# Second attention: the six weighings of a quad in one group, turned probabilities in six buffers

## What was changed

The six weighings of a quad stand in one group at the end of the round, behind the first two score tiles of the next quad. Between the three pairs of turns stand the `up` part (now behind the pair of turns) and one score tile (the third between the first two pairs, the fourth between the second and the third). The turned probabilities have six buffers instead of four; the two new ones lie in a region that the kernel uses before and after this attention for other tiles. The copies wait for the weighing six blocks back.

```diff
--- before.py
+++ after.py
@@ -244,7 +244,8 @@
         turn_b = [at(f"turn_b{n}", [P, ALL], F32, r_ya + 14 * KB + 3 * KB * n) for n in range(2)]
         prob_b = [at(f"prob_b{n}", [P, ALL], F32, b) for n, b in enumerate(
             [r_s + 3 * KB * i for i in range(6)] + [r_ya + 17 * KB, r_ya + 20 * KB])]
-        pT_b = [at(f"pT_b{n}", [P, S], F32, r_yb + 24 * KB + 2 * KB * n) for n in range(4)]
+        pT_b = [at(f"pT_b{n}", [P, S], F32, b) for n, b in enumerate(
+            [r_yb + 24 * KB + 2 * KB * i for i in range(4)] + [r_tmp, r_tmp + 2 * KB])]
         no_mask = at("no_mask", [P, 1], F32, r_s + 18 * KB)
         r_bc_b = [at(f"r_bc_b{n}", [P, 2, 2, B_V], F32, b) for n, b in enumerate([r_ya + 23 * KB, r_ya + 31 * KB])]
         o_gated_b = [at(f"o_gated_b{n}", [P, 2 * P], F32, r_h + 30 * KB + KB * n) for n in range(2)]
@@ -1126,9 +1127,9 @@
 
             def b_copy(c):
                 act.wait_ge(s_btr, c + 1)
-                if c >= 4:
-                    act.wait_ge(s_bpv, c - 3)
-                nc.scalar.activation(pT_b[c % 4][:, :], ps[:, 4 + c % 2, :], ACT.Copy).then_inc(s_bcp, 1)
+                if c >= B_KEYS:
+                    act.wait_ge(s_bpv, c - B_KEYS + 1)
+                nc.scalar.activation(pT_b[c % B_KEYS][:, :], ps[:, 4 + c % 2, :], ACT.Copy).then_inc(s_bcp, 1)
 
             def b_split(j):
                 act.wait_ge(s_bout, 2 * j + 2)
@@ -2596,7 +2597,7 @@
                 for half in range(2):
                     h = 2 * (x // 2) + half
                     last = mm(ps[half * B_V:(half + 1) * B_V, 6, 0:C], vb[:, b, h * B_V:(h + 1) * B_V],
-                              pT_b[c % 4][:, half * C:(half + 1) * C], start=(b == 0), stop=(b == B_KEYS - 1))
+                              pT_b[c % B_KEYS][:, half * C:(half + 1) * C], start=(b == 0), stop=(b == B_KEYS - 1))
                 last.then_inc(s_bpv, 1)
 
             def b_spread(x):
@@ -2611,23 +2612,19 @@
             b_scores(0, 1)
             for x in range(B_QUADS + 1):
                 for b in range(0, B_KEYS, 2):
-                    if x < B_QUADS - 2:
-                        up(x + 2, b // 2)
                     if x:
                         b_turn(x - 1, b)
                         b_turn(x - 1, b + 1)
-                    if b == 0 and x < B_QUADS:
-                        b_scores(x, 2)
-                        b_scores(x, 3)
-                    if x and b:
-                        b_weigh(x - 1, b - 2)
-                        b_weigh(x - 1, b - 1)
+                    if x < B_QUADS - 2:
+                        up(x + 2, b // 2)
+                    if b < 4 and x < B_QUADS:
+                        b_scores(x, 2 + b // 2)
                 if x < B_QUADS - 1:
                     b_scores(x + 1, 0)
                     b_scores(x + 1, 1)
                 if x:
-                    b_weigh(x - 1, B_KEYS - 2)
-                    b_weigh(x - 1, B_KEYS - 1)
+                    for b in range(B_KEYS):
+                        b_weigh(x - 1, b)
                     b_spread(x - 1)
             pe.wait_ge(s_bmax, 4 * B_QUADS)
             def f_turn(k):
```

## The computation

```python
def block(i):                                   # 128 queries
    s = (jnp.einsum('bqhd,bkhd->bhqk', qn_b, kn_all)
         + jnp.einsum('bqhr,bkr->bhqk', qr_b, kr_all)).astype(jnp.float32) * scale
    p = jax.nn.softmax(s, axis=-1).astype(dt)
    return jnp.einsum('bhqk,bkhd->bqhd', p, v_all)
...
y = (o * jax.nn.silu(g)) @ w_o
```

## Baseline

| what | value |
|---|---|
| time, median of 3 runs | 1574.75 us (1574.63 to 1576.04) |
| span of the profiled execution | 1578.2 us |
| TensorE (PE) busy over the span | 1515.5 us, 96% |
| VectorE (DVE), ScalarE (ACT) busy | 784.6 us (50%), 649.7 us (41%) |
| PE on the chain that ended last | 84% of the span |
| second attention, first score to last transpose | about 1299.6 to 1520.0 us |
| PE, DVE, ACT busy from 1388 to 1414 us (26 us) | 26.00, 11.79, 14.52 us |
| granted clock of PE in that stretch | 1.00 |
| one steady round of the loop | 14.04 us (turns at 1410.53 and at 1424.57 us) |
| idle PE ahead of the third `up` part of round 0 | 0.77 us, ended by DVE |

### Profiler output for the unedited kernel

How to read it: one execution, slowest core, us unless ns; L and a number is a source line. 1 busy time by engine, 2 the same in 40 slices (tenths; PEclk the granted TensorE clock), 3 DMA queues, 4 the chain that set the end, 5 groups by cost and what they waited for, 6 DMA issues and landing times.

```text
span 1578.2 us, 21757 instructions
## 1 busy us (share of the span) xinstructions
PE 1515.5 (96%) x8728; PEld 1239.1 (79%) x8728; DVE 784.6 (50%) x1494; ACT 649.7 (41%) x1057; POOL 538.7 (34%) x472
## 2 busy tenths in 40 slices
PE   6999999999979999999999999999998989999997
PEld 6898988888768878888788987766787866666676
DVE  2868177283576315441465314777325445444423
ACT  6333333332532332123530325777424325555652
POOL 3433234332344364446332333333431330111231
PEclk9999999999989999999999999999998999999999
DMA  6533323234112145433212110210111220000011
GB/s 215 179 103 126 115 76 112 91 103 128 54 54 59 60 164 173 149 118 107 94 60 74 54 63 0 75 31 11 39 57 41 67 54 11 11 21 27 32 49 54
DMA packets 129395, 122.71 MB, mean 78 GB/s; under 512 B 11428, under 2 KB 125232, under 8 KB 129296
## 3 DMA queue, kind: packets, MB, share of 16 engines
q1 hardware_dynamic: 129182, 121.30, 24.3%
q10 hardware_dynamic: 114, 0.03, 0.0%
HBM read 116.87 MB, written 2.10 MB: 75 GB/s over the span
## 4 chain that ended last, share of the span: by engine, by line
PE 84%; DVE 11%; ACT 2%; issue 1%; SPq 0%; DMA 0%; POOL 0%; DVEq 0%; ACTq 0%
PE ps L2102 10%; PE ps L2104 10%; PE ps L2103 10%; PE ps L2577 4%; PE ps L2598 3%; PE ps L2163 3%; PE ps L2425 3%; PE ps L2587 3%; PE ps L2416 3%; PE ps L2323 3%; PE ps L2322 2%; PE ps L2324 2%; PE ps L2191 2%; PE ps L2578 2%; DVE q_two L1424 2%; PE ps L2094 2%
## 5 line engine op out<-in xcount | busy, mean ns | idle before, releaser
L1189 POOL TENSOR_TENSOR w_lo<-raw,w_hi 128x512 fp32r<-128x512 f32 x320 | 425.4, 1361 | 708.5 <-ACT w_hi L703 650.1
L2102 PE MATMUL ps<-h_hi,w_hi 128*128 128x512 f32 x632 | 254.9, 403 | 8.3 <-DVE u_g L1623 4.3
L2104 PE MATMUL ps<-h_hi,w_lo 128*128 128x512 f32 x632 | 248.8, 394 | 0.0
L2103 PE MATMUL ps<-h_lo,w_hi 128*128 128x512 f32 x632 | 248.8, 394 | 0.0
L703 ACT ACTIVATE w_hi<-raw 128x2048 fp32r<-128x2048 f32 (+1 forms) x77 | 145.5, 1890 | 126.5 <-PE ps L2104 52.0
L2102 PEld LDWEIGHTS ps<-h_hi,w_hi 128*128 128x128 f32 x632 | 120.7, 191 | 37.4 <-issue 11.5
L2104 PEld LDWEIGHTS ps<-h_hi,w_lo 128*128 128x128 f32 x632 | 120.2, 190 | 26.1
L2103 PEld LDWEIGHTS ps<-h_lo,w_hi 128*128 128x128 f32 x632 | 120.6, 191 | 23.9 <-issue 0.2
L1991 DVE CUSTOM_DVE_ANT_0 prob_b<-ps,no_mask 128x768 f32<-128x768 f32 x64 | 61.1, 954 | 72.7 <-PE ps L2578 72.7
L1131 ACT ACTIVATE pT_b<-ps 128x512 f32<-128x512 f32 x96 | 52.1, 594 | 71.3 <-PE ps L2587 71.3
L2094 PE MATMUL ps<-w_hi,h_hi 128*128 128x256 f32 x256 | 73.6, 287 | 0.0
(11 more groups left out here) (452 smaller groups left out, 3417.2 us busy)
## 6 DMA issues: line engine op xcount, KB each, us to landing
raw<-in_w_in_dram SPq DMA_DIRECT2D x32, 1024.0 KB
raw<-in_ada_w_dram SPq DMA_DIRECT2D x12, 1024.0 KB
raw<-in_a_w_in_dram SPq DMA_DIRECT2D x10, 1024.0 KB
raw<-in_w_in_dram SPq DMA_DIRECT2D x16, 512.0 KB
ada_strip<-in_ada_w_dram SPq DMA_DIRECT2D x7, 1024.0 KB, 6.4
ada_half<-in_ada_w_dram SPq DMA_DIRECT2D x10, 512.0 KB, 3.6
raw<-in_b_w_in_dram SPq DMA_DIRECT2D x5, 1024.0 KB
raw<-in_w_proj_a_dram SPq DMA_DIRECT2D x4, 1024.0 KB
```

The lines of the kernel that those rows point to most:

```text
L1189: last = nc.gpsimd.tensor_tensor(w_lo[:, ph.w(s), p], raw[:, s % 2, p], w_hi[:, ph.w(s), p].bitcast(F32), ALU.subtract)
L2102: mm(ps[:, j, :], wh[:, k, c], xh[:, k, :], start=(k == 0), stop=False)
L2103: mm(ps[:, j, :], wh[:, k, c], xl[:, k, :], start=False, stop=False)
L2104: last = mm(ps[:, j, :], wl[:, k, c], xh[:, k, :], start=False, stop=(k == KT - 1))
```

## Expected

The prediction took TensorE to bound the stretch: 15 rounds times 0.68 us saved is 10.2 us, with most of round 0's 0.77 us wait 10.9 us, so 1574.75 - 10.9 = 1563.9 us, between 1561.5 and 1568.0.

## Measured

The edit hardly moved the run time (-0.38%).

With the change the kernel took 1569.12 us (median of 6 runs, 1568.25 to 1570.49) against 1574.85 us of the kernel before (median of 6 runs, 1573.86 to 1577.17). The ratio is 0.9962, with a 95% interval of 0.9951 to 0.9974: 0.38% faster. That is 5.7 us by the medians and 6.0 us by the ratio, where 10.9 us were forecast.

A forecast was written before the change was run, and what follows sets the result against it.

The forecast's parts named there:

- TensorE bounds the stage: Steady round of 14.04 us: TensorE never idle, VectorE and ScalarE busy about half, so only TensorE's order and switches count.
- the gain is in the borders: Groups of weighings: each separate one costs 0.34 us beyond its products; three become one, 0.68 us less per round.
- The new borders are free: Turns to three-pass products, these to scores, scores to turns: estimated to cost nothing extra.
- The rival that the prediction named: Each of three new borders from turns to three-pass products costs 0.34 us; round 14.38, kernel 1579 us; slower: chance 0.02.
- No new waits: TensorE in the new order: no new waits expected, no size given.
- the gap between the first and the second part of the products: Key and query products: gap shrinks from 3.3 to about 2.2 us; VectorE needs only one read of about 0.7 us.
- the copies of the turned probabilities: ScalarE's copies: six buffers hold the whole quad, and the last copy should be done before the next quad's scores.
- The first and the last rounds: Round 0 loses most of its 0.77 us wait; the last round, bound by ScalarE's copies, changes about zero.
- The idle 0.77 us ahead of the third part in round 0: Round 0: most of this wait was to go, as a score tile now stands there.
- the sum: 15 rounds with turns and scores times 0.68 is 10.2 us; with round 0's wait, together 10.9 us.
- The round behind it, taken as unchanged: Last round, without scores or products between its turns: stays bound by ScalarE's copies, gain about zero.

## Review

### Why the gain was about half of the forecast

**The main cause.** The change gains 0.70 us in a round of TensorE's work, and in every second round it gives 0.77 us back to a new wait: the first score tile of the next quad follows directly behind the third and last part of the query and key products of a round, and its semaphore condition asks for the keys of that very part, so it waits until VectorE has copied them out of PSUM. The profile after shows that wait seven times, 0.51 us of idle TensorE each, released by the 0.42 us copy; counted by the length of the rounds (14.11 against 13.34 us) it costs 0.77 us each, 7 x 0.77 = 5.4 us. With the third part moved ahead of the last pair of turns and its copy ahead of a maximum on VectorE, all twelve steady rounds took 13.34 us and the attention 209.86 us instead of 214.92; before the change it took 220.43. The change with that repair is thus worth 10.6 us in the attention, and the change as made kept 5.5 us of it there and 5.7 us in the time of the kernel (1574.85 to 1569.12 us).

**TensorE bounds the stage, and the gain is in the borders: right.** The forecast was that only TensorE's own order counts and that each separate group of weighings costs 0.34 us beyond its products. No matmul was removed, and the steady rounds without a wait fell from 14.04 to 13.34 us; 13.36 was forecast. With the weighings split into two groups again and all else as changed, each steady round grew by 0.34 us and the kernel took 1574.51 us, which cannot be told from the kernel before (ratio 0.9993, 0.9981 to 1.0005).

**The new borders are free: right.** That turns next to the three-pass products cost nothing extra had been an estimate. In the profile after, a pair of turns takes 0.79 us up to the three-pass products behind it and their first product 0.31 us, together 1.10 us, as much as 0.87 and 0.23 us without that border. The rival that the prediction named, 0.34 us for each border from turns to three-pass products and a round of 14.38 us, did not come about.

**No new waits: wrong, and this is the step that failed.** The prediction expected no new wait, and the profile after has seven, 0.77 us each. It had looked at the gap between the first and the second part of the products (rightly: that gap shows no wait) and at the copies of the turned probabilities (rightly for the steady rounds). It did not ask the same of the third part. In every second round that part makes keys of the pair of heads that is scored next. Before the change 0.97 us of turns and 1.01 us of weighings stood between the two and hid the copy; the change moved the part behind the turns and the weighings to the end, and nothing was left between. Two lines of the wait conditions would have shown it: scores of quad 2j wait for 6 x (j + 1) copies, and round x issues copies up to 3 x (x + 3), which for x = 2j - 1 is the same number.

The same lines show that the wait is not forced by the data. The first two score tiles of quad 2j read the keys of head 2j, complete after 6 x j + 3 copies; the part in question makes keys of head 2j + 1, which only the third and the fourth tile read, a round later. So a finer wait condition should remove the wait without any reordering. This is read from the code; no run shows it.

**The first and the last rounds: right in part.** The idle 0.77 us ahead of the third part in round 0 is gone in the profile after, since a score tile stands there, as forecast. Of the 15 rounds that the sum counted at 0.68 us, the last one, which scores only half as many tiles, gained 0.30 us (8.62 to 8.32). The round behind it, taken as unchanged, became 0.17 us longer (6.55 to 6.72 us), with a second wait of 0.20 us for ScalarE's copies. Against the seven waits these are small.

**What else was moved.** With the weighings in one group and everything else in the order of before, the steady rounds took 13.50 us and the kernel 1568.12 us against 1576.21 us of the kernel before, with an attention of 213.70 us. So the other half of the change, the score tiles between the turns and the products behind them, costs 1.2 us of the attention as it was written (214.92 us). With the wait repaired as above it saves 3.8 us (209.86 us): 0.16 us in each of the twelve steady rounds and 1.9 us in the rounds before and behind them.

The Trainium skill, "TensorEngine Tiling (Array Packing)", section "Tiling Modes", says that going over to another tiling mode drains TensorE while tiles of one mode work independently. The weighings write 64 partitions per head with 64-column weights (128*64 in the profile), all around them use 128*128, and the 0.34 us of a separate group without any wait in the records agree with that rule. No run here changed the mode alone, so it is shown that a separate group costs 0.34 us, and not that the drain is the reason.

### What to carry to other kernels

When work is regrouped on the engine that bounds a stage, write down for every moved piece what waits for its result next, on every engine, and how much work stands between in the new order; a dependence that holds only in every second round is easily missed in the steady picture. If a gain per round is sure and the total is not, compare rounds and not totals: two lengths by turns (13.34 and 14.11 us) name a wait tied to odd or even rounds at once. Read a semaphore threshold against what the waiting instruction reads: here it asks for twice the heads that the tile needs. And moving a producer earlier on one engine helps only as far as the consumer's list on the other engine lets it: here TensorE's move alone took back 0.33 us of a wait of 0.77, VectorE's alone made the attention 2.4 us longer, and both together removed it.

### What the hardware showed that was not expected

The weighings, which write 64 partitions each, run at twice the rate of the scores. Sixteen more matmuls of 256 columns add 1.73 us to a group (2.81 against 1.08 us), 0.108 us each, while a matmul of the same length in the scores takes 0.215 us (two in 0.43 us). Two halves working side by side would give this; no run here has one half alone, so that reason is not shown.

The idle time in the records understates a wait on this engine: 0.51 us was shown as idle, 0.67 us was the delay of the scores' start, and 0.77 us was what the round lost, because the first pair of matmuls behind the wait took 0.96 us instead of 0.86. Shorter waits were not shown as idle at all: with the grouping alone the third part started 0.15 us late behind a copy, and with only VectorE's copy moved a score tile started 0.25 us late behind a maximum, both without a mark.
